# Paged latent attention on one core: a group's page request split by partitions and issued at two later points

**Trace summary.** The page is one execution under the profiler, slowest core; times in us unless marked ns, Lnnn a source line. Parts: engine busy times, 40 slices in busy tenths (PEclk is TensorE's granted clock), DMA queues, the critical chain, the costliest instruction groups (busy, mean ns, idle before and its releaser), DMA issues.

```text
span 1903.6 us, 34740 instructions
## 1 busy us (share of the span) xinstructions
PE 1818.1 (96%) x15038; PEld 1586.6 (83%) x15038; DVE 1213.8 (64%) x1531; ACT 568.4 (30%) x946; POOL 566.9 (30%) x392
## 2 busy tenths in 40 slices
PE   7999999898998999989998899999999999999998
PEld 6989889785665444449997699999999999999998
DVE  5586786565877877874343756883675276374475
ACT  5233321353553544552122431220111021011026
POOL 2212222250001343432225533333333333333530
PEclk9999999998999999999999999999999999999999
DMA  7121121232001988843035411112111211211202
GB/s 245 45 58 42 50 58 41 44 83 89 1 1 57 383 308 317 335 166 103 23 89 162 159 57 44 56 29 61 45 42 41 63 39 38 62 41 45 78 23 92
DMA packets 162309, 176.75 MB, mean 93 GB/s; under 512 B 21983, under 2 KB 146933, under 8 KB 157773
## 3 DMA queue, kind: packets, MB, share of 16 engines
q1 hardware_dynamic: 146240, 93.54, 16.6%
q0 software_dynamic: 7168, 75.50, 10.3%
q10 hardware_dynamic: 8750, 5.49, 1.0%
HBM read 161.33 MB, written 13.27 MB: 92 GB/s over the span
## 4 chain that ended last, share of the span: by engine, by line
PE 86%; DVE 8%; issue 3%; ACT 1%; DMA 1%; POOL 1%; SPq 0%; ACTq 0%; DVEq 0%; POOLq 0%
PE PS L799 21%; PE PS L801 20%; PE PS L800 20%; PE PS L1117 4%; PE PS L836 4%; PE PS L1150 3%; PE PS L1014 2%; PE PS L1107 1%; PE PS L1132 1%; PE PS L1055 1%; PE PS L881 1%; PE PS L987 1%; PE PS L1323 1%; PE PS L1325 1%; PE PS L1324 1%
## 5 line engine op out<-in xcount | busy, mean ns | idle before, releaser
L737 POOL CAST whi<-wraw 128x1024 fp32r<-128x1024 f32 (+4 forms) x142 | 137.6, 969 | 920.3 <-PE PS L801 863.2
L799 PE MATMUL PS<-BH,whi 128*128 128x344 f32 x1152 | 368.9, 320 | 0.0
L800 PE MATMUL PS<-BL,whi 128*128 128x344 f32 x1152 | 367.1, 319 | 0.0
L801 PE MATMUL PS<-BH,wlo 128*128 128x344 f32 x1152 | 367.0, 319 | 0.0
L739 POOL TENSOR_TENSOR wlo<-wraw,whi 128x1024 fp32r<-128x1024 f32 (+4 forms) x142 | 310.3, 2185 | 11.4
L800 PEld LDWEIGHTS PS<-BL,whi 128*128 128x128 f32 x1152 | 216.2, 188 | 0.5 <-issue 0.5
L799 PEld LDWEIGHTS PS<-BH,whi 128*128 128x128 f32 x1152 | 216.2, 188 | 0.5 <-issue 0.5
L801 PEld LDWEIGHTS PS<-BH,wlo 128*128 128x128 f32 x1152 | 216.2, 188 | 0.0
L799 PE MATMUL PS<-XH,whi 128*128 128x344 f32 x528 | 180.1, 341 | 3.2 <-DVE XL L1897 3.2
L2368 DVE TENSOR_TENSOR XT<-PS,XT 128x1032 f32<-128x1032 f32 x48 | 59.2, 1232 | 175.9 <-PE PS L801 175.8
L800 PE MATMUL PS<-XL,whi 128*128 128x344 f32 x528 | 171.0, 324 | 0.0
(11 more groups left out here) (447 smaller groups left out, 3639.7 us busy)
## 6 DMA issues: line engine op xcount, KB each, us to landing
wraw<-in_w_up_dram SPq DMA_DIRECT2D x44, 512.0 KB, 3.7
wraw<-in_w_in_dram SPq DMA_DIRECT2D x20, 512.0 KB, 4.1
wraw<-in_w_down_dram SPq DMA_DIRECT2D x24, 256.0 KB, 2.8
wraw<-in_w_down_dram SPq DMA_DIRECT2D x16, 320.0 KB, 3.2
xt_kept<-XT SPq DMA_DIRECT2D x1, 4128.0 KB, 13.1
XT<-xt_kept SPq DMA_DIRECT2D x1, 4128.0 KB, 13.8
xstage<-in_x_prompt_dram SPq DMA_DIRECT2D x8, 512.0 KB, 11.9
wraw<-in_w_out_dram SPq DMA_DIRECT2D x8, 512.0 KB, 4.2
```

Of the source, the lines that this page charges most:

```text
L737: gp.tensor_copy(hi, raw).then_inc(w_hi_done, 1)
L799: pe.matmul(out, wh[:, t, 0:m], hi[:, tile(t), s], start=(t == first), stop=False)
L800: pe.matmul(out, wh[:, t, 0:m], low, start=False, stop=False)
L801: ins = pe.matmul(out, wl[:, t, 0:m], hi[:, tile(t), s], start=False, stop=(t == last))
```

**Starting point.**

- time before, median of 3 runs: 1894.48 us (1892.32 to 1897.83)
- the profiled execution's own time: 1905.5 us
- its span: 1903.6 us
- mean granted TensorE clock: 0.986
- busy over the span: TensorE, VectorE, ScalarE, GpSimd: 96%, 64%, 30%, 30%
- DMA issues of the page requests (line 757), rc: 32, 0.94 us each on GpSimd
- page traffic, whole kernel (queue q0): 75.50 MB in 7,168 packets
- instruction traffic, 640 to 835 us (queue q8): 30 packets, 0.49 MB
- TensorE weight loads of L1117 idle until "issue", 640 to 835 us: 33.6 us in 83 waits, the longest 3.3 us
- VectorE idle before the maximum (L2288), 640 to 835 us: 38.3 us, all until TensorE's L1132
- VectorE idle before key turns (L2283) and rotary turns (L2274), same stretch: 0.0 us

**Task.**

```python
q_lat = jnp.einsum('bthn,lhn->bthl', q_nope, w_uk)
s_past = (jnp.einsum('bthl,bpl->bhtp', q_lat, ckv_past)
          + jnp.einsum('bthr,bpr->bhtp', q_rope, krope_past))
...
s = jnp.concatenate([s_past.astype(jnp.float32), s_new], axis=-1) * scale
p = jax.nn.softmax(s, axis=-1).astype(c_kv.dtype)
lat = (jnp.einsum('bhtp,bpl->bthl', p[..., :P], ckv_past)
       + jnp.einsum('bhts,bsl->bthl', p[..., P:], c_kv))
```

**Patch.** The rotary keys of a group are asked for first, and the latent rows in two requests, one for partitions 0 to 63 and one for partitions 64 to 127. From the sixth group on the rotary keys and the first half wait, beyond the values of group g - 5, for the maximum of group g - 4; the second half waits for the first key turn of group g - 2. The indices of the upper partitions are kept in a tile of their own, which begins at partition 0. The count that VectorE waits for goes from 32 to 48, three requests of 16. In GpSimd's order the second half comes behind `sequence_values`.

```diff
+        idx_high = keep("idx_high", [P // 2, GT], I32)
...
                 elif g >= SLOTS:
                     full(gp, ("go", g - SLOTS))
-                at_ = bass.IndirectOffsetOnAxis(ap=idx[:, g:g + 1].bitcast(U32), axis=0)
-                for dst, rows in ((rc, ckv_rows), (rk, kr_rows)):
-                    gp.indirect_dma_start(out=dst[g % SLOTS][:, :, :].rearrange("p t l -> p (t l)"), out_offset=None, in_=rows,
-                                          in_offset=at_).then_inc(page_in[g % SLOTS], 16)
+                    gp.wait_ge(g_max, g - SLOTS + 2)
+                request(g, rk, kr_rows, 0, P)
+                request(g, rc, ckv_rows, 0, P // 2)
+
+            def load_second_half(g):
+
+                if g >= SLOTS:
+                    gp.wait_ge(kp_turned, KEY_TURNS * (g - 2) + 1)
+                request(g, rc, ckv_rows, P // 2, P)
+
+            def request(g, dst, rows, p0, p1):
+                at_ = bass.IndirectOffsetOnAxis(ap=(idx[0:p1, g:g + 1] if p0 == 0 else idx_high[:, g:g + 1]).bitcast(U32), axis=0)
+                gp.indirect_dma_start(out=dst[g % SLOTS][p0:p1, :, :].rearrange("p t l -> p (t l)"), out_offset=None, in_=rows,
+                                      in_offset=at_).then_inc(page_in[g % SLOTS], 16)
...
                         if g >= SLOTS and (g - SLOTS) % NG == NG - 1:
                             sequence_values(gp, step, (g - SLOTS) // NG)
+                        if g < GT:
+                            load_second_half(g)
...
+            ve.tensor_scalar(idx_high[:, :], bank("idx")[P // 2:P, 0:GT], 8.0, rowof[P // 2:P, 0:1], ALU.mult, ALU.add)
...
             def turn_rope_keys(g):
-                ve.wait_ge(page_in[g % SLOTS], 32 * (g // SLOTS + 1))
+                ve.wait_ge(page_in[g % SLOTS], 48 * (g // SLOTS + 1))
```

More of the change, by code:

```diff
@@ L742, in _ @@
             kr_rows = i["cache_krope"][0].rearrange("n (a t) r -> (n a) (t r)", t=GP)
+            KEY_TURNS = 4
             def load_pages(g):
```

**Outcome.** The edit cost 6.5% of the run time.

The change made the kernel slower: 2025.22 us (median of 10 runs, 2019.45 to 2032.68) beside 1901.72 us for the kernel before (10 runs in the same rounds), a ratio of 1.0654 with a 95% interval of 1.0627 to 1.0681. The profiled execution's span went from 1903.6 to 2020.5 us, by 116.9 us.

A forecast was written before the change was run, and what follows sets the result against it. TensorE was taken to set the pace where the change acts. Of 17.5 us lost over 26 periods, 13 us come back, less 3 us for joins: 10 us faster, 1884 us, 8 in 10 between 1875 and 1897.

The forecast's parts named there:

- The change removes no bytes. It halves what is queued at once.: Page requests: same bytes, second half about half a period later, so an instruction packet should find less ahead of it.
- No page should arrive late: Paged attention: requests come some 2 and 5 us later, but pages are needed about 20 us after their buffer comes free.
- The gain: Paged attention's 26 periods: three quarters of 17.5 us lost come back, 13 us; less 3 us for joins, 10 us faster.
- TensorE waiting for its own instructions: Scores' weight loads idle up to 3.3 us: 16 KB instruction packets share DMA engines with 2.25 MB of queued pages.
- The way to the other side: Instruction packets wait as long as before and seven joins cost 1.5 us each: 1905 us; slower was given 0.13.
- seven joins: GpSimd joining a sample's four groups: ends some 1.4 us later, mostly hidden; 0 to 1 us each, about 3 us total.

**Why the prediction was wrong.**

It forecast 1884 us (1875 to 1897), faster by some 10 us, and the kernel took 2025.22 us, 6.5% longer than before.

**The main cause: a request that writes only partitions 0 to 63, or only 64 to 127, moves its bytes at half the rate.** Before, a request to all 128 partitions ran at 418 GB/s with all DMA engines busy; after the change the same stretch of the program, where nothing waits, shows 221 GB/s with all DMA engines busy. In the steady part 213 GB/s at full share make 11.1 us of a group's 2.36 MB, and the period of a group went from 7.33 to 11.65 us, which over 26 periods is 112 of the 117 us lost in the span. The split alone, without the later waits, took 2019.93 us; the later waits alone, with the rows whole, took 1897.28 us beside 1899.73 us for the kernel before. With the halves written to every other partition instead, nothing else changed in the requests or waits, the kernel took 1913.4 us and the pages came at up to 426 GB/s. With each row cut in two, so that each half went to all 128 partitions at the same two points, it took 1899.68 us.

It is a limit on the receiving side, since the kernel with every other partition reads the same rows and differs only in where they are written. The 64-row requests keep the 16 engines busy (the mean share is 1.0, not 0.5, and 16 packets or a few more are in flight nearly all the time, as in the full stretches before), but a packet holds its engine for 0.73 us on average instead of 0.42 us in the same number of packets to every other partition. The trace does not name a packet's engine, so an even spread over the 16 is read from these two numbers. The Trainium skill, page "SBUF — State Buffer", section "Door 1: The DMA port swizzle (why `[64,N]` ≈ `[32,N]`)", says that a partition's number picks one of 16 ports, and that partitions 0 to 63 reach only eight of them and 64 to 127 the other eight. By that rule the even or the odd partitions reach all 16. The traces agree on both, with 213 to 221 GB/s and 426 GB/s; that it is these ports is the page's statement, and the runs show only which sets of partitions are slow.

**The failed step: "The change removes no bytes. It halves what is queued at once."** From equal bytes the prediction took equal transfer time, that is, it put the cost of splitting a transfer by partitions at nothing without a reason; measured, the split alone brought the rate from 418 to 216 GB/s and cost 120 us (2019.93 beside 1899.73 us). It had before it that the DMA engines were at 0.96 and 387 GB/s, that is, almost full: a loss of rate there had nowhere to hide. Of a period of 6.66 us at its smoothest, 2.36 MB at 418 GB/s take 5.6 us; at the 213 GB/s that the split left they take 11.1 us, more than the period. To ask what the split does to the rate would have turned the forecast from faster to slower.

**"No page should arrive late" rested on a lead that was counted too long.** The prediction said that a page is needed about 20 us, three periods, after its buffer comes free. In the trace of before it was 15.8 to 20.6 us from the sixth group on, and the short end where the periods were smooth: the request for group 16 goes out at 705.81 us and VectorE turns that group's rotary keys at 721.62 us. With all latent rows asked for at the later point, VectorE waited for pages seven times, 4.9 us in all; so the lead is about used up there, but it was not what cost the time. In the kernel after, VectorE waited 69.1 us for pages in 280 us, because they came slowly.

**The gain did not come either.** The prediction read the uneven periods before as TensorE waiting for its own instructions behind 2.25 MB of queued pages, and took 13 us back for shorter queues. With the requests halved along the row, spaced as in the change and at full rate, the kernel took 1899.68 us, a ratio of 1.002 (0.9984 to 1.0055), and the idle time of the scores' weight loads until "issue" was 42.5 us, beside 36.8 us before. Halving and spacing the requests gave nothing back that the times show; the interval leaves room for some 3 us, not for 10, though in that kernel late joins of a sample's groups (6.9 us of ScalarE's waits) may hide a few more. The waits until "issue" also move from execution to execution: they were 28.1 us in the profiled execution of the kernel with whole rows asked for late, whose time is no better. Whether they are for instructions stays open: no run moved the instructions.

**The way to the other side was named wrongly.** It was given as 1905 us, by seven joins of a sample's groups that each end 1.5 us too late. Joins did run late in the kernel with every other partition, but only by 8.1 us in four of ScalarE's waits, under half a per cent of the time; the 6.5% came from elsewhere. After the change itself there was one such wait, of 2.5 us.

**What to carry to other kernels.**

Before a transfer is split, ask which partitions each part writes: split along the free dimension, so that every part still goes to all 128 partitions, or give each part partitions from the whole range, as every other one here. The contiguous halves 0 to 63 and 64 to 127 halved the rate here (213 beside 418 GB/s); other sets, such as 32 to 95, were not run. The loss showed in the time because the kernel needed more than the halved rate: 2.36 MB in a period of 7.33 us is 322 GB/s. Look at the GB/s beside the share: a full share at half the rate tells of slow transfers, not of more work. A gain of 10 us that is read from one profiled execution is no larger than the spread between executions of one kernel (1891.72 to 1906.57 us), so time the part first.

**What the runs showed of the hardware.**

- Two requests that follow one another directly, one to each half of the partitions, do not make up for one another: 216 GB/s. The same rows written to every other partition run at up to 426 GB/s.
- The DMA engines were full with requests of 64 rows (share 1.01 over the 16); the halved rate shows as longer packets (1.23 us beside 0.61 us for a 16 KB row), not as idle engines.
- A request to all 128 partitions is slowed too by half-partition traffic around it: the packets of the rotary keys (4 KB each) took 0.31 us in the median after the change, beside 0.16 us before and 0.16 us for the first 64 of them after the change, which stood at the head of the queue.
- The time between one request and the next on GpSimd is nearly the same for 64 rows as for 128 (0.90 us and 0.94 us of work, and 0.30 us between two): halving a request saves GpSimd 0.04 us.
- With TensorE held up by late pages, its mean granted clock fell to 0.77 between 730 and 760 us, where it was busy for 21.40 of 30 us; part of that stretch was thus at 1.2 GHz and not 2.4. It did not set the pace there, since the DMA engines were full throughout.
